# Last four heads reordered: decode values of the forgetting heads on TensorE, part of the out-projection moved into the last head

## What was changed

- Norm jobs of the last key pair and one O tile move into head 12. Heads 13 to 15 are written out: on VectorE and ScalarE each head's softmax comes before most leftovers.
- The decode token's forgetting half: one maximum over pages and own key; the eight value pages are multiplied with the exponentials on TensorE (job `dec_pages`), accumulated in one bank as 8 heads by 512 columns; VectorE keeps each head's own part and scales it. GpSimd and VectorE no longer weigh these pages.
- The out-projection of the forgetting half: tiles 0 to 4 are projected for pairs 0 to 2 around the last values product; the second block adds the last pair, and projects tiles 5 to 7 whole. The tiles lie three to a bank, and their scaling goes in three groups.
- The MLP's weight tiles 6 to 15 are requested in three portions between the last out weights instead of behind them.

```diff
+    12: key_jobs(7) + [("dec_decay",)] + out_jobs(0),
+    13: out_jobs(1) + [("dec_max",)] + out_jobs(2),
+    14: out_jobs(4) + [("dec_den",)],
+    15: out_jobs(5) + [("dec_out", 1)] + out_jobs(6),
+BEFORE_SCORES = {12: norm_jobs(7)}
+BEFORE_VALUES = {13: [("dec_shift",)] + out_jobs(3), 14: [("dec_pages",)], 15: out_jobs(7)}
...
-EARLY = 6
+LATE_AT = {("W", RAW - 1): (0, 6), ("W", 5): (6, 10), ("W", 6): (10, 12), ("W", 7): (12, LATE)}
...
-                weigh_pages(pool, b, s, 1, POOL_PAGES, s["weighed"], s["page_sum"], (PAGES, PAGES - 1))
...
+            elif kind == "dec_pages":
+                split = lambda x: x.rearrange("p (h d) -> p h d", d=HD)
+                dve.wait_ge(s["dec_rden"], 1)
+                dve.tensor_tensor(split(decoded(b)), split(bank[0:H_FOX, :]),
+                                  b["dec_rden"][0:H_FOX, :].unsqueeze(2).broadcast_to([H_FOX, H_FOX, HD]), ALU.mult).then_inc(done, 1)
...
+        largest(14)
+        empty(("dec_shift",))
+        empty(("O", 3))
+        normalise(14)
...
+        empty(("O", 4))
+        empty(("dec_den",))
+        turned_high(14)
+
+        largest(15)
+        normalise(15)
+        empty(("dec_pages",))
+        empty(("O", 5))
+        empty(("dec_out", 1))
+        dve.wait_ge(s["o_moved"], NH - 2)
+        dve.wait_ge(s["dve_empty"], emptied(("dec_out", 1)))
+        for k in range(SB_PAIRS - 1):
+            at = 2 * KT + SB_PAIRS + k
+            dve.tensor_scalar(b["o"][:, k, :], b["o"][:, SB_PAIRS + k, :], gain[:, at:at + 1], None, ALU.mult).then_inc(s["on_fox"], 1)
+        empty(("O", 6))
+        turned_high(15)
+        empty(("O", 7))
...
+            elif kind == "dec_pages":
+                pe.wait_ge(s["dec_e"], 1)
+                out = bank[0:H_FOX, :]
+                for page in range(PAGES):
+                    slot, count = unit_arrived(("v", 1, page))
+                    pe.wait_ge(s["cache_in"][slot], count)
+                    pe.matmul(out, b["dec_t"][:, page, :], cache_slot(b, slot), start=(page == 0), stop=False, skip_group_check=True)
+                pe.wait_ge(s["new_w"], 1)
+                for g in range(2):
+                    last = pe.matmul(out[:, g * GW:(g + 1) * GW], b["new_w"][0:META + 1, :], b["v"][0:META + 1, g, NBLK - 1, :],
+                                     start=False, stop=True, skip_group_check=True)
...
             turn(n, 0)
             turn(n, 1)
+            for job in BEFORE_SCORES.get(n, []):
+                run(job)
             if n + 1 < NH:
                 scores(n + 1)
             turn(n, 2)
+            for job in BEFORE_VALUES.get(n, []):
+                run(job)
             if n == NH - 1:
-                run(("dec_out", 1))
+                pe.wait_ge(s["p_raw"], NH // 2)
+                pe.wait_ge(s["on_fox"], SB_PAIRS - 1)
+                for t in PROJ_FIRST:
+                    fox_out(pe, b, s, t, range(SB_PAIRS - 1))
             values(n)
+            if n == NH - 1:
+                for t in PROJ_SECOND:
+                    fox_out(pe, b, s, t, range(SB_PAIRS - 1))
+PROJ_FIRST, PROJ_SECOND = (0, 1, 2), (3, 4)
+def fox_out(pe, b, s, t, pairs):
+    item = ("W", KT // 2 + t // 2)
+    raw_ready(pe, s, PLACE[item])
+    w = b["raw"][:, PLACE[item] % RAW, 0:D].rearrange("p (t k n) -> p t k n", t=2, k=SB_PAIRS)
+    for k in pairs:
+        last = pe.matmul(proj_place(b["ps"], t), w[:, t % 2, k, :], b["o"][:, k, :], start=(t % 3 == 0 and k == 0),
+                         stop=(k == SB_PAIRS - 1), skip_group_check=True)
+    return last
...
+    PROJ_GROUPS = [(0, 3), (3, 6), (6, 8)]
...
-                act.activation(sq1[:, k, :], x1[:, k, :], ACT.Square).then_inc(x_read, 1)
+            act.activation(flat(sq1[:, :, :]), flat(x1[:, :, :]), ACT.Square).then_inc(x_read, 1)
...
+            pe.wait_ge(o_gained, 1)
             for t in range(KT):
+                fox_out(pe, b, s, t, last_pair if t in PROJ_FIRST + PROJ_SECOND else range(SB_PAIRS)).then_inc(proj, 1)
```

More of the change, by code:

```diff
@@ L57 @@
 CACHE = 6
+LAST = 13
 Z_BANK, TURN_BANKS, OUT_BANK, JOB_BANKS = 0, (3, 7), 4, (5, 6)
@@ L239, in cache_slot, with weigh_pages @@
     return b["a"][:, (slot - CACHE) * (D // 2):(slot - CACHE + 1) * (D // 2)]
[L242 to L248, removed]
+def weigh_pages(eng, b, s):
+    weights = b["dec_s"][:, 0]
+    first = cache_slot(b, 0)
+    for i, page in enumerate(range(PAGES)):
+        slot, count = unit_arrived(("v", 0, page))
         x = cache_slot(b, slot)
@@ L252, in weigh_pages @@
         eng.tensor_tensor(x3, x3, weights[:, page, :].unsqueeze(2).broadcast_to([P, H_FOX, HD]), ALU.mult
-                          ).then_inc(weighed, 1)
-        eng.wait_ge(weighed, before[0] + i + 1)
+                          ).then_inc(s["weighed"], 1)
+        eng.wait_ge(s["weighed"], i + 1)
         if i:
             if i > 1:
-                eng.wait_ge(page_sum, before[1] + i - 1)
-            eng.tensor_tensor(first, first, x, ALU.add).then_inc(page_sum, 1)
+                eng.wait_ge(s["page_sum"], i - 1)
+            eng.tensor_tensor(first, first, x, ALU.add).then_inc(s["page_sum"], 1)
 def page_logs(b):
@@ L339, in attention_phase @@
              "qs_hi qs_lo own_in front_v front_moved decay_zero ramp masks o_sq2 o_part o_root on "
-             "rows cache_prod after dec_k weighed page_sum weighed_dve page_sum_dve own_value dec_exp dec_cap dec_log "
-             "dec_sp dec_w own_prod dec_mx dec_e dec_part dec_m dec_f dec_fe o_pages dec_scaled dec_rden new_w").split()
+             "rows cache_prod after dec_k weighed page_sum dec_exp dec_cap dec_log "
+             "dec_sp dec_w own_prod dec_mx dec_e dec_part dec_m dec_scaled dec_rden new_w on_fox").split()
     s |= {n: m.sem(n) for n in names}
@@ L468, in _ @@
                 sp.wait_ge(s["job"], JOB[("K", PAIRS - 1, len(CHUNKS) - 1)] + 1)
[L469 to L472, removed]
-EARLY = 6
+            for late in range(*LATE_AT.get(STREAM[i], (0, 0))):
+                load_late(sp, d, b, s, late)
+LATE_AT = {("W", RAW - 1): (0, 6), ("W", 5): (6, 10), ("W", 6): (10, 12), ("W", 7): (12, LATE)}
 def late_tile(b, i):
@@ L548, in _ @@
                 pool.wait_ge(s["dec_w"], 1)
-                weigh_pages(pool, b, s, 0, range(PAGES), s["weighed"], s["page_sum"], (0, 0))
+                weigh_pages(pool, b, s)
             if n == 9:
@@ L715, in _ @@
         keys_high(0, 1)
-        for n in range(NH):
+        for n in range(LAST):
             fox, h, p = n >= NH // 2, n % 2, n // 2
@@ L790, in _ @@
                 act.activation(b["norm"][:, 0:T], b["k"][:, :], ACT.Square).then_inc(s["k_sq"], 1)
[L791 to L802, removed]
+            turned_low(n)
+            if n == LAST - 1:
+                for job in norm_jobs(7):
+                    empty(job)
+                root_keys(7)
+            turned_tail(n)
             if n in (3, 5):
@@ L815, in _, with decoded @@
                 act.activation(b["o_sq"][:, :, :], b["o"][:, 0:SB_PAIRS, :], ACT.Square).then_inc(s["o_sq2"], 1)
-def own_value(b):
-    return b["q_spread"][:, :].rearrange("p (g n) -> p g n", g=2)
+        queries_ready(7)
+        keys_high(7, 0)
+        weights_of(13)
+        out_moved(12)
+        keys_high(7, 1)
+        turned_low(13)
+        turned_tail(13)
+        weights_of(14)
+        act.wait_ge(s["dve_empty"], emptied(("dec_shift",)))
+        act.activation(b["dec_t"][:, :, :], b["dec_t"][:, :, :], ACT.Exp).then_inc(s["dec_e"], 1)
+        out_moved(13)
+        turned_low(14)
+        turned_tail(14)
+        weights_of(15)
+        out_moved(14)
+        turned_low(15)
+        turned_tail(15)
+        out_moved(15)
+def decoded(b):
+    return b["q_spread"][0:H_FOX, :]
 def heads_vector(block, b, s):
@@ L911, in empty @@
                 half = job[1]
[L912 to L915, removed]
-                    dve.wait_ge(s["dec_rden"], 1)
-                    factor = b["dec_f"][:, 0].rearrange("p (a h) -> p a h", h=2)
-                    for h in range(2):
-                        at = slice(h * HD, (h + 1) * HD)
-                        dve.tensor_tensor(out[at], cols[at], factor[at, :, h], ALU.mult).then_inc(s["o_pages"], 1)
-                    dve.wait_ge(s["o_pages"], 2)
-                    last = dve.tensor_tensor(out, out, bank[:, SB_PAIRS:2 * SB_PAIRS], ALU.add)
-                    last.then_inc(done, 1)
+                dve.tensor_copy(b["o"][:, half * SB_PAIRS:(half + 1) * SB_PAIRS, OWN], bank[:, 0:SB_PAIRS]).then_inc(done, 1)
         def keys_low(p, h):
@@ L1017, in _, with last_keys, largest, normalise @@
         keys_low(0, 1)
-        for n in range(NH):
+        def last_keys():
+            k, i = b["k"][:, :], SB_PAIRS - 1
+            dve.wait_ge(s["k_norm"], i + 1)
+            dve.scalar_tensor_tensor(k, k, b["qk_gain"][:, 1:2], b["norm"][:, 0:T], ALU.mult, ALU.mult
+                                     ).then_inc(s["k_done"], 1)
+            dve.wait_ge(s["k_done"], i + 1)
```

(90 more changed lines are left out.)

168 lines of the change are left out of this document (63 added, 105 removed).

## What the kernel has to compute

```python
h = rms_norm(x, g)
q, k, v, logf = project(h)                      # 16 heads of 64, D = 1024
o_sb = stick_breaking(q_sb, k_sb, v_sb)         # heads 0..7
o_fx = softmax(q.k/8 + C[t] - C[s]) @ v         # heads 8..15, C = cumsum(logf)
x = x + concat(rms_norm(o_sb), rms_norm(o_fx)) @ w_out
x = x + square(relu(rms_norm(x) @ w_up)) @ w_down   # d_ff = 4096
# decode: one token per core against 8 cached pages of 128 rows, the same layer
```

## Baseline

| | us |
|---|---|
| time, median of 3 runs | 491.96 (490.86 to 492.52) |
| the profiled execution's own time | 491.47 |
| its span (slowest core, core 1) | 489.7 |
| TensorE busy | 467.2 (95%) |
| VectorE busy | 310.4 (63%) |
| ScalarE busy | 223.3 (46%) |
| GpSimd busy | 83.0 (17%) |

### Its profile

One profiled execution on the slowest core, in us unless ns is written; L12 is line 12 of the kernel. 1 busy time (PEld: TensorE's weight loads), 2 busy tenths in 40 slices (PEclk: granted clock), 3 DMA queues, 4 the chain that ended last, 5 costly groups with the idle time before them and its releaser, 6 DMA issues. The chain is left out here.

```text
span 489.7 us, 7975 instructions; the slowest of 8 cores (474.4 to 489.7 us)
## 1 busy us (share of the span) xinstructions
PE 467.2 (95%) x3198; PEld 424.9 (87%) x3198; DVE 310.4 (63%) x442; ACT 223.3 (46%) x409; POOL 83.0 (17%) x89
## 2 busy tenths in 40 slices
PE   5999999899999999999999999876899999999997
PEld 5998999899979989879899789665899999999995
DVE  2992575737568475575445664587359677767774
ACT  4936443640462363662541451531166555455550
POOL 1043100001010050028724035073000000000000
PEclk9799999999999999999999999987778888888888
DMA  7943462211540750061135046930687889999401
GB/s 201 304 163 119 161 190 85 88 44 42 132 131 0 216 151 24 1 218 39 50 108 151 1 135 187 270 106 37 208 307 243 261 258 287 277 298 277 165 0 45
DMA packets 21047, 73.22 MB, mean 150 GB/s; under 512 B 3165, under 2 KB 3169, under 8 KB 21010
## 3 DMA queue, kind: packets, MB, share of 16 engines
q1 hardware_dynamic: 16018, 55.71, 36.7%
q0 software_dynamic: 4992, 16.99, 11.5%
HBM read 63.60 MB, written 9.09 MB: 148 GB/s over the span
## 5 line engine op out<-in xcount | busy, mean ns | idle before, releaser
L1144 PE MATMUL ps<-sb_w_hi,sb_h_hi 128*128 128x256 f32 (+3 forms) x288 | 83.5, 290 | 6.7 <-DVE sb_w_lo L832 4.8
L1145 PE MATMUL ps<-sb_w_lo,sb_h_hi 128*128 128x256 f32 (+3 forms) x288 | 81.9, 284 | 0.0
L1146 PE MATMUL ps<-sb_w_hi,sb_h_lo 128*128 128x256 f32 (+3 forms) x288 | 81.7, 284 | 0.0
L1595 PEld LDWEIGHTS ps<-sb_h,sb_late 128*128 128x128 f32 x512 | 73.1, 222 | 2.4
L1595 PE MATMUL ps<-sb_h,sb_late 128*128 128x129 f32 x512 | 73.6, 307 | 0.0
L1144 PE MATMUL ps<-sb_h_hi,sb_w_hi 128*128 128x348 f32 (+1 forms) x192 | 62.4, 325 | 0.0
L1145 PE MATMUL ps<-sb_h_lo,sb_w_hi 128*128 128x348 f32 (+1 forms) x192 | 61.9, 322 | 0.0
L1146 PE MATMUL ps<-sb_h_hi,sb_w_lo 128*128 128x348 f32 (+1 forms) x192 | 61.8, 322 | 0.0
L1144 PEld LDWEIGHTS ps<-sb_w_hi,sb_h_hi 128*128 128x128 f32 (+1 forms) x288 | 52.2, 181 | 10.5 <-issue 5.8
L1145 PEld LDWEIGHTS ps<-sb_w_lo,sb_h_hi 128*128 128x128 f32 (+1 forms) x288 | 52.4, 182 | 0.6
L1146 PEld LDWEIGHTS ps<-sb_w_hi,sb_h_lo 128*128 128x128 f32 (+1 forms) x288 | 52.2, 181 | 0.6
(11 more groups left out here) (259 smaller groups left out, 829.8 us busy)
## 6 DMA issues: line engine op xcount, KB each, us to landing
sb_late<-w_late SPq DMA_DIRECT2D x64, 512.0 KB, 6.0
sb_raw<-w_first SPq DMA_DIRECT2D x22, 512.0 KB, 6.2
k_out<-sb_k POOLq DMA_DIRECT2D x8, 520.5 KB, 4.9
v_out<-sb_v POOLq DMA_DIRECT2D x4, 1024.0 KB, 5.5
sb_raw<-w_late SPq DMA_DIRECT2D x8, 512.0 KB, 3.4
sb_raw<-x_all SPq DMA_DIRECT2D x4, 521.0 KB, 9.4
sb_v<-x_all SPq DMA_DIRECT2D x4, 521.0 KB, 13.7
sb_cache<-w_v SPq DMA_DIRECT2D x2, 528.0 KB, 9.9
```

The lines of the kernel that those rows point to most:

```text
L1144: pe.matmul(out, hi[0], hi[1], start=start, stop=False, skip_group_check=True)
L1145: pe.matmul(out, hi[0], lo[1], start=False, stop=False, skip_group_check=True)
L1146: return pe.matmul(out, lo[0], hi[1], start=False, stop=stop, skip_group_check=True)
L1595: last = pe.matmul(ps[:, j % 4, 0:NQ], tile("up", j)[:, k * P:(k + 1) * P], h2[:, k, :], start=(k == 0), stop=(k == KT - 1))
```

## A guess before measuring

It took the kernel as bound by TensorE almost everywhere, and between head 13 and the MLP by what TensorE waits for. Terms of 0 + 2 + 3.5 + 1.5 = 7 us saved gave 485.0 us, range 480 to 489.5.

## On the chip

The kernel now needs 3.3% less time.

The changed kernel takes 475.61 us (median of 4 runs, 473.67 to 477.44) beside 492.18 us for the kernel before (4 runs). The ratio is 0.9671, with a 95% interval of 0.9604 to 0.9739. Some executions take longer because one die shows a lower clock, that of the first trace of the kernel before among them, so the 16.6 us do not compare like with like; medians in this text count every execution, ratios only the undisturbed ones.

What follows compares the result with a forecast made beforehand.

Steps and rivals of the forecast that it cites:

- Waits of TensorE in heads 13 and 14: Between 311 and 341 us: about 8 us of TensorE gaps, the largest 3.8 us before head 14's values; about 6 back.
- Page products on TensorE: Eight added products of 512 columns and two of 256, in head 15's softmax: 8 to 9 us in all.
- The decode products of one column: Tiny decode products on TensorE at 347.2 to 350.5 us: shrink from 3.3 us to about 1.
- near zero for all else up to the last values: Up to the last values product: 6 us of gaps plus 2.3 of decode products minus 8.5 of page products.
- this sum of the prediction: Up to the last values product: 6 + 2.3 - 8.5, near zero, plus some 2 us from the clock.
- the clock term: Up to the last values product: some 2 us, as granted clock (0.90 there) drops less when TensorE idles less.
- The out-projection: Behind the last head: fifteen of 32 products move forward; 3.5 us from the chain starting sooner, 1.5 from waits filled.
- the forecast of 7 us for the stretch: Up to the MLP: 0 + 2 + 3.5 + 1.5 = 7 us saved, giving 485 us.
- The MLP is TensorE's on the slowest core, so this passes to the end.: MLP behind the out-projection: the 7 us saved ahead of it reach the kernel's end.

## Afterwards

### Why the direction was right and the size wrong

**The main cause.** The change saves about 7 us ahead of the MLP. The stretch from the new token's decay product behind head 12 to the first up product takes 49.5 to 50.3 us (median of eight cores; 49.4 to 52.6 on any core) instead of 57.0 to 57.1 (55.6 to 59.7). Two causes share this. GpSimd no longer weighs pages beside VectorE: with that work alone left out of the kernel before, the stretch took 49.3 us. And the rest of the change, the softmax ahead of the leftovers above all, holds without that: with about as much GpSimd work put back into the changed kernel, the stretch took 53.1 us, 3.9 less than in the kernel before. The rest of the first 16.6 us was not shown to come from the change. In the first trace of the kernel before, all four cores of one die ran the MLP at a granted clock of 0.81, 125.6 to 126.1 us long; in the first trace of the changed kernel all eight cores ran it at 1.00 in 108.9 to 109.1 us. On core 1, the slowest, this gave 17.1 us, of which a late start in shared code took 11.0 back. For the slowest of all cores it is worth 4.2 us, because another core of the kernel before, at full clock but late, ended only 4.2 us sooner (485.5 against 489.7); 2.4 us more are that the latest core of the changed kernel began the stretch that much earlier, and 2.6 that the profiled executions, from which all this is read, do not stand at the medians (14.0 us apart instead of 16.6). On a second chip the change brought 489.73 to 481.08 us, on a third 492.91 to 486.78.

**Waits of TensorE in heads 13 and 14.** The prediction counted 8 us of gaps and expected 6 back. Of TensorE's idle time between the decay job and the MLP 6.5 us went on core 1 (9.5 to 3.0), so this size was right. It was right too that the wait of 3.80 us before head 14's values would go. Its reason was half of the truth: it blamed the order, the decode chain and two weighted pages standing before the transposed copy. With the old order and GpSimd's page work alone left out, this wait fell to 0.57 us or less. Beside GpSimd an 8-column operation of VectorE took 1.04 us, without it 0.17; a product pair of 512 columns 2.48 us instead of 1.40. With GpSimd's work put back into the changed kernel, which took 488.8 us beside 494.2 for the kernel before, the stretch is 53.1 us: some 3.5 of the 7 us go, the rest stays. So the rest of the change is worth 3.9 us (57.0 to 53.1) even beside GpSimd, and it has room for the page products that TensorE now does itself.

The Trainium skill (SBUF — State Buffer, "Who interferes with whom") says that a VectorE instruction with two SBUF inputs contends with a GpSimd instruction that reads SBUF, and that a reduction does not. The trace agrees: the products above grew, while beside GpSimd the maximum over 1040 scores, read from PSUM, stayed at 1.23 us, and a maximum over 64 columns read from SBUF stayed at 0.26 us.

**Page products on TensorE.** The prediction had 8 to 9 us for eight products of 512 and two of 256 columns. Its own price of 0.9 to 1.1 us for 512 columns gives 8.1 to 9.9. Measured: 5.32 + 1.88 + 1.02 = 8.2 us. Right, and head 15's softmax hid behind them as expected. The decode products of one column shrank from 3.3 to 1.05 us, also as expected.

**Half clock in the stretch.** The prediction allowed 2 us for a clock that drops less, and near zero for all else up to the last values. On core 1 the clock was 0.85 in the stretch and is 1.00 now, and from the stretch's start to the end of the last values the time fell from 46.2 to 42.0 us. With the out-projection put back alone, as this sum of the prediction has it, it is 39.9 us: 6.3 us saved where the prediction had 2. As gaps, decode products and page products came out near their terms, what is left points to the clock term as the one that was too small; no run takes it apart. Filling the gaps with unused products did not help (stretch 57.0 us): on a core that then kept full clock through head 14, the clock still fell to 0.53 right behind the decode products of one column. On all 32 cores in the four traces with the old order it fell while these products ran or within 1.4 us behind them. The change replaces these twelve products by four of one column over 8 partitions (1.05 us), and in the six traces with the new order no core fell between them and the end of the last values. That they are the cause is argued from this, not shown by a run that changes them alone.

**The out-projection.** The prediction expected 5 us from moving fifteen products forward: 3.5 from the shorter chain and 1.5 from waits filled. From the last values to the first up product the time on core 1 fell by 3.7 us (11.2 to 7.5). But with the projection put back alone, a kernel of 482.5 us beside 489.2 for the kernel before, the whole stretch was 50.2 us against 49.5: the move is worth about 0.5 us, as nine of the products now stand before the last values. It is the step that failed inside the 7 us. That the forecast of 7 us for the stretch nevertheless came close to the measured 7.5 is luck: a term of 5 us that was worth about half a microsecond, and one of 2 us that was worth 6.3, nearly cancelled.

**"The MLP is TensorE's on the slowest core, so this passes to the end."** This is the step that put the time outside the range. It took both the MLP's length and which core is last as fixed. The trace of before showed 0.81 throughout on die 0 and 1.00 on die 1, 125.6 us beside 108.5 for the same work, and the prediction gave that no term and no chance. Nor did it price how late a core comes to the stretch, which that trace also showed: core 5 began it at 319.6 us, the others at 305 to 313. A term for either clock would have been worth up to 4.2 us on the slowest of all cores and moved the forecast to about 481 us (492 - 7 - 4.2); the rest of the way to 475.6 is the late core (2.4 us in the profiled executions, and 3.7 us between the executions of the changed kernel, 475.7 to 472.0) and the 0.5 us by which the stretch gained more than 7. The gain from a clock and from a late core that the forecast did not name is luck and no merit of the change.

The Trainium skill (TensorE: Matmul & The Clock Gate, Part 1) describes a peak-current limit that sets a whole die to 13/16 of 2.4 GHz once at least three of its cores run dense matmuls. 13/16 is the 0.81 of the traces, and in the first trace of before it is one whole die from the MLP's start to its end. The runs disagree in two points: eight cores ran the MLP of the changed kernel at 1.00 in its first trace, and with the projection put back cores 0 and 1 kept 1.00 between 380 and 400 us while cores 2 and 3 of the same die did not:

```profile
core 0: us, PE busy (x) PEld busy (x) DVE busy (x) ACT busy (x) POOL busy (x), PEclk, DMA share, GB/s
380.00:400.00 20.00, 20.00 (x139) 18.33 (x138) 16.95 (x20) 12.51 (x27) 0.00 (x0) 1.00 0.97 311
...
core 2: us, PE busy (x) PEld busy (x) DVE busy (x) ACT busy (x) POOL busy (x), PEclk, DMA share, GB/s
380.00:400.00 20.00, 20.00 (x135) 18.42 (x134) 16.21 (x19) 12.16 (x26) 0.00 (x0) 0.95 0.95 302
core 3: us, PE busy (x) PEld busy (x) DVE busy (x) ACT busy (x) POOL busy (x), PEclk, DMA share, GB/s
380.00:400.00 20.00, 20.00 (x137) 18.47 (x136) 16.49 (x20) 12.77 (x27) 0.00 (x0) 0.95 0.97 304
```

**What stays open.** What sets 0.81, and why the first pair differed as it did, is not settled. A return from half clock shortly before the MLP does not suffice: 3.55 us of idle put there brought the cores to 0.59 and back to 0.99 within 8 us, and no spell of 0.81 came with it. Yet the kernels do differ in when it comes. In the four traces with the old order, that with GpSimd silenced among them, the first 0.81 behind the out-projection came within 5 us of the MLP's start on 26 of 32 cores; in the six with the new order, those with idle added, with the projection put back and with GpSimd's work put back among them, it came on no core before 15 us into the MLP. So none of these three alone sets it, and what else in the change delays it was not tried. A shorter MLP does not follow: on the chip where both kernels were traced it took 109.4 to 115.4 us before and 109.0 to 115.8 after.

### What to carry to other kernels

Before an engine's operations are taken as too many or in the wrong order, compare their lengths with the same shapes elsewhere: here an 8-column operation of 1 us instead of 0.17 showed that GpSimd stood in VectorE's way, and in the old order taking that work away alone was worth 7.7 us. Price a moved piece of work over the whole stretch, with the piece alone put back, since what leaves one side of a wait can come back on the other. When the trace shows the same phase at two granted clocks on two dies, give both to the range, and ask which core is the slowest once the slow die is not. Judge a schedule by the stretch it changes and by the least disturbed core.

### What the runs showed of the hardware

- VectorE beside GpSimd: 1.04 against 0.17 us for 128x8, 2.11 against 1.23 us for 64x1040 with two SBUF inputs; 1.35 against 0.76 us for the 1040-column scaling of the weights, which has one large SBUF input. Operations with one input from PSUM kept their length (0.29 us for 128x129).
- The MLP takes 109.0 us at 1.00 and 126 us at 0.81, and anything between when spells of 0.81 come; such spells began and ended together on cores 0 and 1, 2 and 3, 4 and 5, 6 and 7, as between 380 and 400 us above.
- TensorE counted as fully busy with products of one column for 3.3 us, and its clock was at 0.53 right behind; without GpSimd's page work, where no wait of over 1.13 us stood before them on that core, at 0.60 and 0.54 in the two windows of 4 us behind.
